# Transposes of norm rows and of probabilities moved from TensorE to the DMA queue of SyncE, in an encoder layer on eight cores

## What was changed

From pass 3 on, `flip` becomes `xflip` (a DMA transpose from `XN` to the matmul's operand, issued by SyncE) and `gain` (VectorE multiplies in place), and the `turn` steps of a tile become one `xturn` (a DMA transpose of all eight heads and three blocks). The last tile of each middle stage keeps its `turn` steps and its second-layer `flip`. `P` and `PT` get another layout, each exponential waits for the one before it, and the placement numbers are changed.

```diff
@@ -66,37 +66,40 @@
 AT = {
     "gu0": (1, 1, 0, 1, 0, 0, 1, 1, 0, 0, 1, 1, 3, 1, 1, 1, 0, 1, 1, 3, 1, 1),
     "gu1": (5, 4, 4, 1, 3, 3, 5, 3, 3, 3, 1, 3, 5, 3, 3, 4, 5, 3, 3, 4, 4, 4),
-    "wd0": (0, 1, 1, 3),
+    "wd0": (0, 1, 3, 1),
     "wd1": (1, 3, 5, 4),
-    "win": (55.59, 7.41),
-    "wout": (0.41, 2.84),
-    "lag": 3.76,
+    "win": (55.08, 7.24),
+    "wout": (0.22, 2.65),
+    "lag": 2.5,
     "tables": 84.93,
     "pool": 94.01,
     "gfin": 27.35,
     "through": (3.8, 10.79),
     "start0": 1.26,
-    "period": 18.26,
-    "proj": (1.81, 3.24, 6.75),
-    "heads": 5.05,
-    "score": (7.0, 8.8, 11.35, 13.0),
-    "exp": 1.72,
+    "period": 18.57,
+    "proj": (1.47, 3.04, 6.55),
+    "heads": 6.16,
+    "score": (6.71, 8.51, 11.06, 12.71),
+    "exp": 2.02,
     "prob": 15.12,
-    "pool_d": 9.31,
-    "turn": (1.97, 3.03, 4.34),
-    "attn": 7.25,
-    "out": (12.31, 13.7),
-    "norm2": 16.67,
-    "norm1": 11.37,
-    "end_turn": (0.6, 0.66, 1.21),
+    "pool_d": 11.32,
+    "turn": (1.97, 2.8, 4.34),
+    "attn": 7.42,
+    "out": (11.55, 13.1),
+    "norm2": 15.82,
+    "norm1": 10.52,
+    "end_turn": (0.6, 0.66, 1.26),
     "end_attn": 2.12,
-    "end_out": (3.33, 3.91),
+    "end_out": (3.45, 3.91),
     "end_norm2": 6.03,
-    "chain": (0, 1.62, 3.62),
+    "chain": (0, 1.5, 3.5),
     "end_chain": (0, 0, 3.2),
     "down_before": 0.15,
     "down_own": 0.94,
+    "x_after": 0.1,
+    "gain": 3.0,
 }
+DMA_TURNS_FROM = 3
 GU_WRITTEN = [AT["gu0"], AT["gu1"]]
 WD_WRITTEN = [AT["wd0"], AT["wd1"]]
 
...
@@ -207,6 +210,24 @@
     out += [(o + AT[end + "attn"], ("attn", k))]
     out += [(o + AT[end + "out"][nh], ("out", k, nh)) for nh in range(2)]
     out += norm_steps(k, 2, o + AT[end + "norm2"], AT[end + "chain"])
+    return out
+
+
+def turned_by_dma(s, places):
+
+    last = mid_tiles(hosted(s))[-1] if hosted(s) is not None else None
+    out = []
+    for x, st in places:
+        kind = st[0]
+        if kind == "flip" and (st[1], st[2]) != (last, 2):
+            at = next(q for q, other in places if other == ("xn",) + st[1:])
+            out += [(at + AT["x_after"], ("xflip",) + st[1:]), (at + AT["gain"], ("gain",) + st[1:])]
+        elif kind == "turn" and st[1] != last:
+            if st[2] == 0:
+                at = next(q for q, other in places if other == ("prob", st[1]))
+                out.append((at + AT["x_after"], ("xturn", st[1])))
+        else:
+            out.append((x, st))
     return out
 
 
...
@@ -288,6 +309,8 @@
 
         if s + 1 < NPASS and hosted(s + 1) is not None and 1 <= hosted(s + 1) <= 6:
             places += norm_steps(4 * hosted(s + 1) + 1, 1, len(fills) - 12.0)
+        if s >= DMA_TURNS_FROM:
+            places = turned_by_dma(s, places)
         places.sort(key=lambda q: q[0])
         k = 0
         for x, u in enumerate(fills):
...
@@ -398,11 +422,11 @@
         QT = sb("QT", [128, 2, 4, 128], BF16)
         KT = sb("KT", [128, 6, 128], BF16)
         SC = sb("SC", [128, 8, 385], F32)
-        P = sb("P", [128, 8, 388], BF16)
+        P = sb("P", [128, 8 * 384 + 8], BF16)
         NM = sb("NM", [128, 2, 8], F32)
         DEN = sb("DEN", [128, 2, 8], F32)
         RD = sb("RD", [128, 2, 8], F32)
-        PT = sb("PT", [128, 3, 8, 128], BF16)
+        PT = sb("PT", [128, 8, 3, 128], BF16)
         MIXT = sb("MIXT", [128, 2, 8, 128], BF16)
         PS = [E(nc.psum_tensor(f"ps{i}", [128, 512], F32)) for i in range(8)]
 
...
@@ -555,6 +581,33 @@
             s = first_pass_of(t) if use == 0 else second_pass_of(t)
             li = pass_tiles(s).index(t)
             return XNT[s % 2][:, :, li * 128:(li + 1) * 128]
+
+        def by_dma(t, use):
+            return (t, use) in gains
+
+        def xn_slot(t, use):
+            return xn_rows.index((t, use)) % 3
+
+        def row_read(t, use):
+
+            if not by_dma(t, use):
+                return full("flip", t, use)
+            k = xn_rows.index((t, use))
+            return row_turned[k % 3], 16 * len([m for m in range(k % 3, k + 1, 3) if by_dma(*xn_rows[m])])
+
+        def row_there(t, use):
+
+            return (gained, gains.index((t, use)) + 1) if by_dma(t, use) else free("flip", t, use)
+
+        def prob_read(t):
+            if ("xturn", t) in place:
+                return prob_turned, 16 * nth("xturn", t)
+            return full("turn", t, len(block_of(t)) - 1)
+
+        def head(h, lo, hi):
+
+            at = 384 * (h % 4 * 2 + h // 4)
+            return P[:, at + lo:at + hi]
 
         def psb(*key):
             return PS[bank(*key)][:].bitcast(BF16)
...
@@ -574,7 +627,7 @@
                         if c == 0:
                             use = 2 * PASSES[ps][0]
                             for t in pass_tiles(ps)[o // 128:(o + nn) // 128]:
-                                e.wait_ge(*free("flip", t, use))
+                                e.wait_ge(*row_there(t, use))
                     if turn[s][1]:
                         e.wait_ge(*turns_before(*s))
                     for k in range(8):
...
@@ -646,22 +699,26 @@
                     e.wait_ge(*turns_before(*s))
                     to = psb(*s)
                     k0 = 384 - 128 * len(block_of(t)) + 128 * j
-                    for h in range(8):
-                        i = e.transpose(out=to[:, h * 128:(h + 1) * 128], in_=P[:, h, k0:k0 + 128],
+                    for h in (0, 4, 1, 5, 2, 6, 3, 7):
+                        place_of_h = h % 4 * 2 + h // 4
+                        i = e.transpose(out=to[:, place_of_h * 128:(place_of_h + 1) * 128], in_=head(h, k0, k0 + 128),
                                         identity=IDB[:])
                     i.then_inc(psum_full[bank(*s)], 1)
                 elif kind == "attn":
                     t = s[1]
                     js = block_of(t)
-                    for j in range(len(js)):
-                        e.wait_ge(*free("turn", t, j))
+                    if ("xturn", t) in place:
+                        e.wait_ge(*prob_read(t))
+                    else:
+                        for j in range(len(js)):
+                            e.wait_ge(*free("turn", t, j))
                     e.wait_ge(*free("proj", js[-1], 0))
                     e.wait_ge(*turns_before(*s))
                     for j, tj in enumerate(js):
                         for kv in range(2):
                             i = e.matmul(out=PS[bank(*s)][kv * 64:(kv + 1) * 64, :],
                                          lhsT=V[:, tj % 4, kv * 64:(kv + 1) * 64],
-                                         rhs=PT[:, j, kv * 4:(kv + 1) * 4, :], start=(j == 0), stop=(j == len(js) - 1))
+                                         rhs=PT[:, kv:8:2, j, :], start=(j == 0), stop=(j == len(js) - 1))
                     i.then_inc(psum_full[bank(*s)], 1)
                 elif kind == "pool_d":
                     t = s[1]
...
@@ -759,16 +816,18 @@
                     _, t, c = s
                     n = 128 * len(block_of(t))
                     if c == 0 and t > 0:
-                        e.wait_ge(*full("turn", t - 1, len(block_of(t - 1)) - 1))
+                        e.wait_ge(*prob_read(t - 1))
                     for kv in range(2):
                         h = kv * 4 + c
                         e.wait_ge(least_done, nth("score", t, c))
-                        e.activation(out=P[:, h, 384 - n:385], in_=SC[:, h, 384 - n:385], func=AF.Exp, scale=-1.0,
+                        if c + kv > 0:
+                            e.wait_ge(exp_done, 8 * (nth("prob", t) - 1) + 2 * c + kv)
+                        e.activation(out=head(h, 384 - n, 385), in_=SC[:, h, 384 - n:385], func=AF.Exp, scale=-1.0,
                                      bias=NM[:, t % 2, h:h + 1], accum_out=DEN[:, t % 2, h:h + 1]).then_inc(exp_done, 1)
                 elif kind == "turn":
                     _, t, j = s
                     e.wait_ge(*full(*s))
-                    e.activation(out=PT[:, j, :, :].rearrange("p h q -> p (h q)"), in_=psb(*s),
+                    e.activation(out=PT[:, :, j, :], in_=psb(*s).rearrange("p (h q) -> p h q", h=8),
                                  func=AF.Copy).then_inc(psum_free[bank(*s)], 1)
                 elif kind == "attn":
                     t = s[1]
...
@@ -834,6 +893,11 @@
                     e.wait_ge(*full(*s))
                     e.tensor_tensor(out=flip_to(t, use), in0=psb(*s).rearrange("p (k t) -> p k t", k=8),
                                     in1=bc(GFM[:, use, :], 2, 128), op=ALU.mult).then_inc(psum_free[bank(*s)], 1)
+                elif kind == "gain":
+                    _, t, use = s
+                    e.wait_ge(*row_read(t, use))
+                    to = flip_to(t, use)
+                    e.tensor_tensor(out=to, in0=to, in1=bc(GFM[:, use, :], 2, 128), op=ALU.mult).then_inc(gained, 1)
                 elif kind == "proj" and s[2] == 0:
                     t = s[1]
                     if t == 0:
...
@@ -1028,6 +1092,22 @@
```

(29 more changed lines are left out.)

## What the kernel has to compute

```python
D_MODEL, SEQ, D_FF, WINDOW = 1024, 4096, 2816, 128   # 8 heads of 64, 2 kv heads, pool width 512
...
h = x
h = h + 0.5 * swiglu(rms_norm(h, ffn1_norm), w_gate1, w_up1, w_down1)
u = rms_norm(h, mix_norm) @ w_in                      # 1024 -> q 512 | k 128 | v 128 | pool 512
q, k = apply_partial_rope(q), apply_partial_rope(k)
a = window_attention(q, k, v, sink)                   # keys within 128 tokens, a sink logit per head
p = multiscale_pool(pc, pool_w, pool_scale)           # windows 2, 4, 8, 16, minus the token
h = h + concat([a, p]) @ w_out
h = h + 0.5 * swiglu(rms_norm(h, ffn2_norm), w_gate2, w_up2, w_down2)
return rms_norm(h, final_norm)
...
def rms_norm(x, g):
    return x * rsqrt(mean(x * x, axis=-1) + 1e-6) * g
```

## Where the time went without the edit

| | us |
|---|---|
| median of 3 runs (2355.36 to 2360.54) | 2355.59 |
| the profiled execution's own time | 2359.91 |
| its span (slowest core; others from 2331.6) | 2358.4 |
| TensorE busy | 2268.7 (96%) |
| VectorE busy | 1365.5 (58%) |
| ScalarE busy | 808.5 (34%) |
| GpSimd busy | 250.9 (11%) |
| chain of waits: share of TensorE | 90% |
| chain of waits: share of DMA | 6% |
| DMA moved | 378.88 MB, mean 161 GB/s |

### One profiled run, no edit

How to read it: one execution, slowest core, us unless ns; L and a number is a source line. 1 busy time by engine, 2 the same in 40 slices (tenths; PEclk the granted TensorE clock), 3 DMA queues, 4 the chain that set the end, 5 groups by cost and what they waited for, 6 DMA issues and landing times.

```text
span 2358.4 us, 38986 instructions; the slowest of 8 cores (2331.6 to 2358.4 us)
## 1 busy us (share of the span) xinstructions
PE 2268.7 (96%) x12363; PEld 1115.7 (47%) x12588; DVE 1365.5 (58%) x2354; ACT 808.5 (34%) x1546; POOL 250.9 (11%) x497
## 2 busy tenths in 40 slices
PE   6899999999999999999999999999999999999996
PEld 4564444444444444444444445444444445544443
DVE  3454674465744666556754576645765467666644
ACT  2122452233522344224442144312443135444311
POOL 2121111220111200001000010001100010000101
PEclk9999999999999999999999999999999999999998
DMA  8999987979786964545235453354524454333352
GB/s 164 188 176 201 209 180 150 164 205 236 179 212 158 278 168 121 172 159 192 90 126 178 149 168 112 118 170 147 191 94 141 157 174 144 126 114 108 127 177 102
DMA packets 132100, 378.88 MB, mean 161 GB/s; under 512 B 12352, under 2 KB 12864, under 8 KB 131904
## 3 DMA queue, kind: packets, MB, share of 16 engines
q1 hardware_dynamic: 93056, 260.10, 33.7%
q0 software_dynamic: 38848, 116.28, 25.5%
HBM read 398.22 MB, written 51.38 MB: 191 GB/s over the span
## 4 chain that ended last, share of the span: by engine, by line
PE 90%; DMA 6%; issue 2%; ACT 1%; DVE 1%; POOL 1%; SPq 0%; DVEq 0%; POOLq 0%; ACTq 0%
PE ps L581 47%; PE ps L593 25%; PE ps L616 6%; PE ps L704 5%; DMA WGU<-wgu 2%; PE ps L650 2%; PE ps L604 2%; DMA WD<-wd 1%; PE ps L638 1%; DMA WGU<-wgu1b 1%; PE ps L662 1%; PE ps L681 1%; DMA XS<-wgu 1%; DMA wgu1b<-WGU 0%; PE ps L627 0%
## 5 line engine op out<-in xcount | busy, mean ns | idle before, releaser
L581 PE MATMUL ps<-XNT,WGU 128*128 128x512 bf16 (+2 forms) x5862 | 1258.1, 368 | 29.4 <-issue 8.7
L581 PEld LDWEIGHTS ps<-XNT,WGU 128*128 128x128 bf16 x5984 | 576.6, 98 | 633.8 <-issue 49.5
L593 PE MATMUL ps<-WD,HID 128*128 128x512 bf16 x2727 | 635.2, 382 | 14.8 <-DMA WD<-wd 8.4
L721 ACT ACTIVATE TH<-ps 128x512 f32<-128x512 f32 (+1 forms) x374 | 213.3, 570 | 1023.1 <-PE ps L581 1023.1
L804 DVE SCALAR_TENSOR_TENSOR SG<-TH,ps 128x512 bf16<-128x512 f32 (+1 forms) x374 | 244.5, 654 | 420.0 <-ACT TH L721 419.7
L821 DVE SCALAR_TENSOR_TENSOR H<-ps,H 128x512 f32<-128x512 f32 x512 | 350.1, 690 | 224.3 <-PE ps L593 216.3
L593 PEld LDWEIGHTS ps<-WD,HID 128*128 128x128 bf16 x2816 | 270.7, 98 | 333.2 <-issue 29.5
L809 DVE TENSOR_TENSOR HID<-ps,SG 128x512 bf16<-128x512 f32 (+1 forms) x374 | 247.0, 660 | 146.8 <-PE ps L581 121.5
L956 POOL TENSOR_SCALAR SS<-SS 128x1 f32<-128x1 f32 x128 | 37.9, 296 | 1598.9 <-ACT JUNK L728 1594.3
L766 ACT ACTIVATE P<-SC,NM 128x385 bf16<-128x385 f32 (+1 forms) x256 | 153.5, 603 | 70.4 <-DVE NM L875 69.7
L870 DVE SCALAR_TENSOR_TENSOR SC<-ps,MASK 128x384 f32<-128x384 f32 (+1 forms) x256 | 128.1, 542 | 50.4 <-PE ps L638 50.4
(11 more groups left out here) (60 smaller groups left out, 947.1 us busy)
## 6 DMA issues: line engine op xcount, KB each, us to landing
WGU<-wgu2b SPq DMA_DIRECT2D x146, 512.0 KB, 3.5
WGU<-wgu1b SPq DMA_DIRECT2D x136, 512.0 KB, 4.5
WGU<-wgu POOLq DMA_DIRECT2D x70, 512.0 KB, 10.9
WD<-wd2b SPq DMA_DIRECT2D x69, 512.0 KB, 4.8
WD<-wd1b SPq DMA_DIRECT2D x61, 512.0 KB, 5.3
out<-H POOLq DMA_DIRECT2D x32, 512.0 KB, 7.5
WD<-wd POOLq DMA_DIRECT2D x30, 512.0 KB, 10.8
H<-x POOLq DMA_DIRECT2D x27, 512.0 KB, 10.5
```

The source lines that it names most:

```text
L581: i = e.matmul(out=PS[bank(*s)][:, 0:nn], lhsT=w[:, 0 if kind == "gate" else 1, k, :], rhs=XNT[ps % 2][:, k, o:o + nn], start=(k == 0), st ...
L593: i = e.matmul(out=PS[bank(*s)][:], lhsT=HID[:, hid_slot(ps, c), li * 128:(li + 1) * 128], rhs=WD[:, ci, nh * 512:(nh + 1) * 512], start=( ...
L721: e.activation(out=TH[:, k % 2, 0:nn], in_=PS[bank(*s)][:, 0:nn], func=AF.Tanh, scale=0.5).then_inc(tanh_done, 1)
```

## Expected

TensorE was taken as the bound, busy 594.12 of 600 us; removing 66 x 0.45 + 21 x 1.34 = 57.8 us gave 2297.8 us, and 10 us for what comes back made 2307 us, range 2288 to 2355.

## Measured

| | before | after |
|---|---|---|
| time, us | 2355.66 | 2377.89 |
| ratio, 95% interval | | 1.01 (1.0071 to 1.0128) |
| span of the profiled execution, us | 2358.4 | 2376.4 |
| TensorE busy, us | 2268.7 | 2226.7 |
| TensorE not busy, us | 89.7 | 149.7 |

The kernel before was run again beside the experiments, and each ratio is to those runs: it then took 2368.7 us, and 2365.9 beside the last two experiments, some 10 us more than in the table; why was not followed up. The change made the kernel 1% slower. TensorE is busy 42.0 us less and stands idle 60.0 us more; the difference is the 18.0 us by which the span grew.

The account below looks back on a forecast made before the run.

Parts of the forecast that it names:

- What was removed: TensorE's queue: 66 norm-tile flips at 0.45 us and 21 tiles' probability transposes at 1.34 us leave, 57.8 us in all.
- the 10 us put on all that comes back: Allowance for late DMA landings, VectorE waiting at the gain product and TensorE sometimes after it: 10 us, giving 2307 us.
- The DMA's room: DMA has room from 700 us on (share 0.55 and 0.44), little at 394 to 594 us (0.87), the first converted pass.
- If they move like those loads: DMA transposes moving like 512 KB weight loads: norm tiles land in about 2 to 3 us plus queue, probabilities 6 to 8.
- The path by which it came back: Where norm rows land after about 5 us, VectorE waits at the gain product, and sometimes TensorE after it.
- landings of 2 to 3 us plus what is queued: Norm tiles on SyncE's queue: each DMA transpose lands in about 2 to 3 us plus what is queued ahead.
- full PSUM banks: At the gain product: VectorE waits for late norm rows with PSUM banks full, and sometimes TensorE waits after it.
- The probabilities have some 20 us until they are read: Slack between transposing probabilities by DMA and their reading: some 20 us, against a landing in 6 to 8 us.
- The way to slower: SyncE's queue: slow transposes hold up weight loads, costing TensorE 1 us or more for each of 87; 2390 us; slower 0.15.

## Looking back

### Why the prediction was wrong

Forecast were 2307 us, within 2288 to 2355; measured were 2377.9, where the kernel before takes 2355.7.

**What was removed was sized nearly right.** The prediction said that TensorE bounds the kernel, and that 66 transposes of norm tiles at 0.45 us and 21 of probabilities at 1.34 us would leave its queue and shorten the end one for one, 57.8 us in all. Two passes in a row, one with a middle stage and one without, lose 11 norm tiles and three tiles of probabilities, 11 x 0.45 + 3 x 1.34 = 9.0 us. Passes 7 and 8 became 6.6 us shorter (276.5 instead of 283.1), passes 9 and 10 became 8.4 us shorter, and passes 11 and 12, which lose 8.5 us of work, 6.7. With the transposes by DMA only from pass 7 on, the kernel took 2341.95 us beside 2368.7 for the kernel before, a ratio of 0.987.

**The step that failed is the 10 us put on all that comes back.** The span grew by 18.0 us where it was to shrink by 57.8, so 75.8 came back. Some 58 of it lies in passes 3 to 5: they were to lose 15.2 us of work, and took 497.9 us instead of 454.9, 43.0 longer. Another 17 lies in passes 7 to 15, which were to lose 40.4 us and became 23.2 shorter. **The main cause of the measured outcome is that in passes 3 to 5 these transposes ran beside casting loads of weights and stores of weight copies, and so landed late.** With those loads and stores moved to pass 2 and before, and the transposes left in their places in the order of steps, passes 3 to 5 took 430.9 us, 67.0 less than with the change, at the price of 22.7 us more in pass 2. The whole kernel then took 2341.06 us, a ratio of 0.9896 to the kernel before.

**The DMA's room was read from too long an average.** The prediction saw little room in the first converted pass (a DMA share of 0.87 around it) and room from 700 us on, by a mean of 0.55 over 600 us. But pass 5, at 768 to 931 us, has casting loads and stores too, and in the kernel before the DMA share was 0.80 over 750 to 900 us and 0.42 over 1050 to 1200 us:

```profile
750.00:900.00 150.00, 147.55 (x814) 71.18 (x828) 98.48 (x177) 60.97 (x121) 21.46 (x42) 1.00 0.80 211
1050.00:1200.00 150.00, 149.06 (x841) 72.36 (x856) 98.34 (x181) 64.45 (x130) 12.72 (x26) 1.00 0.42 141
```

Pass 5 became 17.5 us longer. After the change the DMA share was 1.12 to 1.45 at 900 to 915 us, with only 65 to 110 GB/s moved, so the share that was free before did not tell what transposes would cost beside such traffic.

**"If they move like those loads" failed too.** The prediction let a transpose move at the rate of a weight load. It took 2.3 times a load's DMA time for each byte (142 GB/s against 327, by the shares of the queue), in 134,880 packets of about 250 bytes. With plain copies of the same bytes in their place, passes 3 to 5 took 473.0 us. So of the 67.0 us, 24.9 are the price of the transpose over a copy. The other 42.1 come from moving those bytes beside the casting loads and stores, and from those loads and stores themselves, beside which the kernel before had lost 10.6 us. The Trainium skill, "DMA: Bandwidth & Descriptors", section "Latency and other measured facts", gives 261 GB/s for a DMA transpose with a non-contiguous middle dimension and more for a contiguous one; this trace does not agree: the fastest transpose of 768 KB took 5.5 us from issue to landing, 786,432 bytes / 5.5 us = 143 GB/s.

**The path by which it came back was half seen.** The prediction let VectorE wait at the gain product and sometimes TensorE after it; so it was, in waits of up to 19.5 us of VectorE and 14.6 us of TensorE, where it had reckoned with landings of 2 to 3 us plus what is queued. It named full PSUM banks as the link; in the longest waits TensorE stood before a `down` for `HID`, or before the projection for its rows, which VectorE had not yet written. "The probabilities have some 20 us until they are read" was taken for enough. With the probabilities alone by DMA they landed up to 34.9 us after their issue, TensorE waited 16.25 us for one, and pass 3 took 190.0 us, as long as with the whole change. Norm rows alone by DMA lost 18.0 us over passes 3 to 5, probabilities alone 22.6, both 43.0.

**The late passes gave less than forecast.** Passes 13 to 15 were to lose 13.9 us of work and became 2.1 us shorter together. In pass 13 TensorE waited up to 6.4 us at the projection for norm rows (core 5), at a DMA share of 0.61 and with no casting load left; with plain copies in place of the transposes the pass still took 139.5 us. So that wait has another cause than the one above, and it was not tested.

**The way to slower was named with the wrong extent.** It said that every one of the 87 transposes would cost 1 us or more, because a transpose holds up the weight loads behind it, 2390 us. The weight loads hardly suffered (median landing 5.2 us instead of 4.5, and 3.9 instead of 3.5); a few transposes in passes 3 to 5 cost up to 14.6 us each, and those after pass 6 little. That 2390 lies nearer to the measured time than 2307 is luck.

**The clock took a part.** The granted clock was 0.83 in the stretch from 500 to 550 us, where TensorE was busy 34.16 of 50 us, and 1.00 where it did not stop. TensorE's busy time fell by 42.0 us where 57.8 us of work were taken off it, with a mean clock of 0.978 instead of 0.990. How much of the difference is the clock's was not measured by itself.

**What stays open:** that a held SyncE queue adds to the loss. In pass 5 both halves together cost 17.5 us, and the halves alone 7.4 and 1.8, and the timeline shows rows standing 14 us behind probabilities; but in pass 3 both together cost no more than the probabilities alone. The transposes on another engine's queue were not tried. Nor is it known whether the casting loads or the stores do the harm.

### What to carry to other kernels

Before work is moved from a bound engine to the DMA, read the DMA share of each stage, not its mean, and what the DMA is doing there: 0.40 to 0.49 in passes 6 to 12 was room, while the passes with casting loads and stores (0.70 to 0.83) had none for transposes. A DMA that an in-order engine waits for costs by its latest landings, not by its median, which was 4 us here for norm rows while the longest was 22.6. Begin such a change where the DMA has room, or first move the one-time traffic ahead of it: both turned a loss of 1% into a gain of about 1%.

### What the runs showed of the hardware

A DMA transpose holds the sequencer that issues it: 1.23 us for 256 KB and 3.5 us for 768 KB at the least, against 0.47 us for a plain copy of either size into a contiguous tile and 0.62 us into `XNT`. Beside casting loads and stores that grows, to 22.2 us for 768 KB, while the plain copy of 768 KB stays at 0.47 to 0.48 us in the same place, although it lands late too (up to 18.2 us). The Trainium skill, "DMA: Bandwidth & Descriptors", section "Issuing engines are not separate DMA queues", calls the time of a sequencer to start a DMA usually small beside the DMA itself; for the plain copies the trace agrees (0.47 of 4.5 us, median), but of the 6.8 us of a transpose of probabilities (median) 4.3 us are its issue.
